# Decoder trunk on eight cores: attention-matrix fold moved behind the B gate, stores on twelve semaphores, launch loads reordered, and convolution band matrices rebuilt in every pass instead of stored and reloaded

### What does this kernel compute?

```python
def mixer_block(u, w_in, conv_a_w, conv_b_w, conv_b_bias, ln_b_g, ln_b_b, w_out):
    z = jnp.einsum("bsd,de->bse", u, w_in)
    b_a, c_a, h_a, v_b, g_b = jnp.split(z, [D_A, 2 * D_A, 3 * D_A, 3 * D_A + D_B], axis=-1)
    y_a = b_a * causal_dwconv(c_a * h_a, conv_a_w)              # 3 taps
    glu = v_b * jax.nn.sigmoid(g_b)
    cb = causal_dwconv(glu, conv_b_w) + conv_b_bias             # 31 taps
    y_b = jax.nn.silu(layer_norm(cb, ln_b_g, ln_b_b))
    y = jnp.concatenate([y_a, y_b], axis=-1)
    return jnp.einsum("bse,ed->bsd", y, w_out)
...
h = x                                                           # (8, 4096, 1024)
for l in range(2):
    h = h + mixer_block(rms_norm(h, norm_mix_g[l]), ...)
    h = h + memory_cross_attention(rms_norm(h, norm_x_g[l]), rms_norm(mem, norm_mem_g[l]), ...)
    h = h + sqrelu_mlp(rms_norm(h, norm_ffn_g[l]), w_up[l], w_down[l])
return rms_norm(h, final_g)
```

### Which lines change?

- Fold of layer 0 runs behind the second B gate instead of between the convolution and the first B gate; its loads stand behind those of the B gate and the second taps in the ring's order, and the stores of its results behind the transfers of y. The sums of the channel norm are put into the second taps of pass 0.
- The band tiles are built from the taps in all eight passes (nine on VectorE, two on GpSimd), never stored and never loaded; the taps' table is fetched anew for each pass. Where VectorE builds them is changed: seven within the gates, one before and one after the last step of the taps.
- Stores rotate over 12 semaphores instead of 4.
- At the launch x's first half is loaded first, all by SyncE's queue, then the vectors, x's second half and the taps' table; the first weights wait for parts of x.

```diff
@@ -34,6 +34,9 @@
 NT = (NG + GC - 1) // GC
 BD = (2, 4, 6)
 BP = (7, 9)
+NST = 12
+BANDS_AT = ({(0, 3): (0,), (1, 0): (1, 2), (1, 1): (3,), (1, 2): (4,), (1, 3): (5, 6)},
+            {(0, 2): (0,), (0, 3): (1,), (1, 0): (2,), (1, 1): (3,), (1, 2): (4,), (1, 3): (5, 6)})
 RING = 10
 SLOT = 2048
 NLAG = NM * PH
@@ -146,12 +149,12 @@
         l = n % nlayers
         b = l * NWB_L
         seq += [weight(n, nlayers, c) for c in (C_G, C_V, C_G + 1, C_V + 1, C_C, C_H)]
-        seq += [("c", l * NT + i) if n < nlayers else ("b", b + W_CONV + i) for i in range(NT)]
+        seq += [("c", l * NT + i) for i in range(NT)]
+        seq += [weight(n, nlayers, c) for c in (C_B, C_C + 1, C_H + 1, C_B + 1)]
         if n == 0:
             for hd in range(4):
                 seq += kv(0, hd) + (prod(0, hd - 1) if hd else [])
             seq += prod(0, 3)
-        seq += [weight(n, nlayers, c) for c in (C_B, C_C + 1, C_H + 1, C_B + 1)]
         seq += [weight(n, nlayers, C_OUT + i) for i in range(4)]
         seq += [("b", b + W_AQ + i) for i in range(4)]
         seq += [("b", b + W_VW + i) for i in range(4)]
...
@@ -291,7 +293,7 @@
         mld = [signal(f"mld{i}", 16) for i in range(2)]
         od = [signal(f"od{i}", 16) for i in range(8)]
         xs = [signal(f"xs{i}", 16) for i in range(2)]
-        st = [signal(f"st{i}", 16) for i in range(4)]
+        st = [signal(f"st{i}", 16) for i in range(NST)]
         gout = [signal(f"gout{j}", 16) for j in range(4)]
         gin = [signal(f"gin{j}", 16) for j in range(4)]
         yout = [signal(f"yout{j}", 16) for j in range(4)]
@@ -341,31 +343,31 @@
             saved_at.update({l * NW_L + c: place_of[("f", l * NW_L + c)][1] for l in range(1, nlayers) for c in range(C_K)})
 
         def stored(kind, cid):
-            return st[store_at[(kind, cid)] % 4]
+            return st[store_at[(kind, cid)] % NST]
 
         def slot_free(q, p):
 
             kind, cid = seq[p - RING]
             if kind != "s":
                 q.wait_ge(full, *freed[p - RING])
-            if kind in "cs" or (kind == "f" and saved_at.get(cid) == p - RING):
+            if kind == "s" or (kind == "f" and saved_at.get(cid) == p - RING):
                 q.wait_ge(stored(kind, cid), kind, cid)
 
-        def build_band(q, l, cc):
-
-            p = place_of[("c", l * NT + cc)][0]
+        def build_band(q, n, cc):
+
+            p = place_of[("c", n % nlayers * NT + cc)][n // nlayers]
             if p >= RING:
                 slot_free(q, p)
-            q.wait_ge(lagd, l)
+            q.wait_ge(lagd, n)
             q.wait_ge(vld, 0)
             x = (min(GC * (cc + 1), NG) - GC * cc) * NLAG
             q.e.tensor_tensor(out=slots[p % RING].full[:, 0:x * CH].rearrange("p (x c) -> p x c", c=CH),
                               in0=lagf.full[:, GC * cc * NLAG:GC * cc * NLAG + x].unsqueeze(2).to_broadcast([128, x, CH]),
                               in1=vec.full[:, V_DIAG:V_DIAG + CH].unsqueeze(1).to_broadcast([128, x, CH]),
-                              op=ALU.mult).then_inc((bandp if cc in BP else band).hit(l, cc), 1)
-
-        def wait_band(q, l, cc):
-            q.wait_ge(bandp if cc in BP else band, l, cc)
+                              op=ALU.mult).then_inc((bandp if cc in BP else band).hit(n, cc), 1)
+
+        def wait_band(q, n, cc):
+            q.wait_ge(bandp if cc in BP else band, n, cc)
 
         def pe_program(q):
             e = q.e
@@ -451,6 +453,8 @@
                     for jj in range(2):
                         in_group("C", n, sc, jj, s, 2 * jp + jj)
                         in_group("H", n, sh, jj, s, 2 * jp + jj)
+                        if n == 0 and (jp, s, jj) == (1, 0, 0):
+                            norm_sums(n)
                 free((sc, sh), ("H", n, 1, 2 * jp + 1))
 
             def conv(n):
@@ -464,12 +468,9 @@
                         ps = bank(key)
                     t, gt = g // GC, g % GC
                     if gt == 0:
-                        p = take("c" if n < nlayers else "b", (l * NT if n < nlayers else l * NWB_L + W_CONV) + t)
+                        p = take("c", l * NT + t)
                         tiles.append(p)
-                        if n < nlayers:
-                            wait_band(q, l, t)
-                        else:
-                            q.wait_ge(loaded(p), p)
+                        wait_band(q, n, t)
                     q.wait_ge(gin[g // PH], n)
                     g0 = g * glc.stride
                     for m in range(NM):
@@ -498,7 +499,7 @@
                 for s in range(NS):
                     for jj in range(2):
                         in_group("B", n, p, jj, s, 2 * jp + jj)
-                if jp == 0:
+                if jp == 0 and n:
                     norm_sums(n)
                 free((p,), ("B", n, 1, 2 * jp + 1))
 
@@ -694,11 +695,11 @@
                 if n == 0:
                     mem_norm()
                 conv(n)
-                if n == 0:
-                    fold(0)
                 gate_b(n, 0)
                 taps(n, 1)
                 gate_b(n, 1)
+                if n == 0:
+                    fold(0)
                 attend(n)
                 up(n)
                 down(n)
@@ -950,15 +951,13 @@
                             chan(("R", n + 1, "mix", 0), RA[0], None)
 
             q.wait_ge(ini, "dummy")
-            for i in (1, 3):
-                e.dma_start(out=h[0].r3(2 * i, 2 * i + 2), in_=xT3[:, 2 * i:2 * i + 2, 0:T]).then_inc(xa[i].hit(0), 16)
             touch(AF.Square)
-            q.wait_ge(vld, 0)
             for c in range(8):
                 q.wait_ge(xa[c // 2], 0)
                 square(-1, "N", 0, c, h[0].c(c), RA[0])
             for n in range(NP):
                 if n == 0:
+                    q.wait_ge(vld, 0)
                     chan(("R", 0, "mix", 0), RA[0], None)
                     for c in range(8):
                         q.wait_ge(xa[4 + c // 2], 0)
...
@@ -1048,10 +1047,8 @@
                 for s in range(NS):
                     for j in range(4):
                         gate_out(n, s, j)
-                        if n < nlayers and s:
-                            build_band(q, n, j + 2)
-                        elif 0 < n < nlayers and j >= 2:
-                            build_band(q, n, j - 2)
+                        for cc in BANDS_AT[n > 0].get((s, j), ()):
+                            build_band(q, n, cc)
                         if (s, j) == (0, 1):
                             for c in range(8):
                                 if n == 0:
...
@@ -1097,11 +1093,9 @@
                 taps2(n, 0, 1)
                 taps1(n, 1, 1)
                 taps2(n, 1, 0)
+                build_band(q, n, 8)
                 taps2(n, 1, 1)
-                if n < nlayers:
-                    for cc in range(6, NT):
-                        if cc not in BP:
-                            build_band(q, n, cc)
+                build_band(q, n, 10)
 
             def conv_out(n, cc):
                 key = ("cw", n, cc)
@@ -1329,8 +1323,6 @@
             for l in range(DEPTH):
                 e.memset(gluh[l].full, 0.0).then_inc(ini.hit("gluh", l), 1)
                 e.memset(chh[l].full, 0.0).then_inc(ini.hit("chh", l), 1)
-            for cc in range(2):
-                build_band(q, 0, cc)
             for c in range(8):
                 add_square(-1, "N", 0, c)
             for c in range(8):
...
@@ -1386,8 +1378,8 @@
                 elif p >= 4:
                     for i in range(4):
                         q.wait_ge(xa[4 + i], 0)
-                elif p:
-                    for i in range(2 if p == 1 else 4):
+                else:
+                    for i in range((1, 2, 4, 4)[p]):
                         q.wait_ge(xa[i], 0)
                 slot = slots[p % RING]
                 if kind == "w":
...
@@ -1425,13 +1410,10 @@
                 store_at[(kind, cid)] = len(store_order)
                 store_order.append((kind, cid))
             i = store_at[(kind, cid)]
-            if i >= 4:
-                q.wait_ge(st[i % 4], *store_order[i - 4])
+            if i >= NST:
+                q.wait_ge(st[i % NST], *store_order[i - NST])
             slot = slots[(saved_at[cid] if kind == "f" else place_of[(kind, cid)][0]) % RING].full
-            if kind == "c":
-                m = (min(NG, GC * (cid % NT + 1)) - GC * (cid % NT)) * NM * 128
-                out, src = wbf[cid][:, 0:m], slot[:, 0:m]
-            elif kind == "f":
+            if kind == "f":
                 out, src = wtb[cid // NW_L * C_K + cid % NW_L], slot[:, 0:2048]
             elif cid[1] == "A":
                 l, hd = cid[0], cid[2]
...
@@ -1516,18 +1498,16 @@
                 for c in (C_G, C_V, C_G + 1, C_V + 1):
                     upto(n, c)
                 q.wait_ge(glud, "V", n, 1, 3)
-                if n < nlayers:
-                    build_band(q, n, BP[0])
+                build_band(q, n, BP[0])
                 taps(n, 0)
```

(49 more changed lines are left out.)

### Where does the old version spend its time?

How to read it: one execution, slowest core, us unless ns; L and a number is a source line. 1 busy time by engine, 2 the same in 40 slices (tenths; PEclk the granted TensorE clock), 3 DMA queues, 4 the chain that set the end, 5 groups by cost and what they waited for, 6 DMA issues and landing times.

```text
span 3299.0 us, 50341 instructions; the slowest of 8 cores (3275.2 to 3299.0 us)
## 1 busy us (share of the span) xinstructions
PE 3170.5 (96%) x15954; PEld 1511.6 (46%) x16240; DVE 1765.0 (53%) x2906; ACT 1372.0 (42%) x2772; POOL 313.5 (10%) x448
## 2 busy tenths in 40 slices
PE   6599999899999999999999999999999999999998
PEld 2344544444454444444445444454445444454443
DVE  5566436764358533665446743476444853367433
ACT  3265312664137521465315731266413752157421
POOL 1122111121001000121000200011000100002000
PEclk9899999999999999999999999999999999999999
DMA  7965994657855222766867222253335522152221
GB/s 175 169 146 121 213 213 105 157 114 151 167 166 185 89 77 64 189 170 137 188 185 246 101 90 77 77 166 109 115 122 163 183 90 77 64 161 96 78 77 64
DMA packets 234368, 440.06 MB, mean 133 GB/s; under 512 B 112800, under 2 KB 126368, under 8 KB 233888
## 3 DMA queue, kind: packets, MB, share of 16 engines
q1 hardware_dynamic: 208640, 339.29, 31.7%
q0 software_dynamic: 24928, 96.48, 17.7%
q10 hardware_dynamic: 544, 1.05, 0.1%
HBM read 439.90 MB, written 100.66 MB: 164 GB/s over the span
## 4 chain that ended last, share of the span: by engine, by line
PE 88%; DMA 6%; issue 2%; ACT 2%; DVE 2%; SPq 0%; DVEq 0%; POOL 0%; ACTq 0%; POOLq 0%
PE ps L409 49%; PE ps L676 27%; PE ps L583 6%; DMA ybc<-arena 2%; DMA arena<-wts 1%; PE ps L622 1%; PE ps L476 1%; DMA arena<-xT 1%; ACT arena L836 1%; PE ps L603 1%; DMA wvw<-arena 1%; DMA arena<-ybc 1%; PE ps L515 0%; DVE arena L1237 0%; ACT arena L736 0%
## 5 line engine op out<-in xcount | busy, mean ns | idle before, releaser
L409 PE MATMUL ps<-arena 128*128 128x512 bf16 x8087 | 1801.0, 380 | 17.8 <-DMA arena<-wts 5.4
L409 PEld LDWEIGHTS ps<-arena 128*128 128x128 bf16 x8256 | 805.3, 98 | 974.6 <-issue 20.4
L676 PE MATMUL ps<-arena 128*128 128x512 bf16 x4016 | 883.4, 379 | 4.2
L1285 DVE TENSOR_TENSOR arena<-arena 128x512 bf16<-128x512 f32 x512 | 354.3, 692 | 505.2 <-ACT arena L932 505.2
L676 PEld LDWEIGHTS ps<-arena 128*128 128x128 bf16 x4096 | 400.6, 98 | 482.5
L932 ACT ACTIVATE arena<-ps 128x512 f32<-128x512 f32 x512 | 305.5, 597 | 553.2 <-PE ps L409 545.0
L736 ACT ACTIVATE arena<-arena 128x512 bf16<-128x512 f32 x392 | 239.6, 619 | 684.0 <-DVE arena L1316 679.4
L1027 DVE TENSOR_TENSOR arena<-arena 128x512 f32<-128x512 f32 x392 | 268.5, 689 | 140.5 <-ACT arena L736 138.1
L1314 DVE TENSOR_TENSOR arena<-ps,arena 128x512 f32<-128x512 f32 x128 | 88.5, 691 | 419.7 <-PE ps L676 419.7
L882 ACT ACTIVATE arena<-arena 128x512 bf16<-128x512 f32 x256 | 184.4, 720 | 125.0 <-DVE arena L1237 122.3
L583 PE MATMUL ps<-arena 128*128 128x512 bf16 x992 | 234.5, 379 | 1.7
(11 more groups left out here) (85 smaller groups left out, 1664.5 us busy)
## 6 DMA issues: line engine op xcount, KB each, us to landing
arena<-wtb SPq DMA_DIRECT2D x230, 512.0 KB, 4.7
arena<-wts POOLq DMA_DIRECT2D x170, 512.0 KB, 10.3
arena<-xT SPq DMA_DIRECT2D x78, 512.0 KB, 8.1
wtb<-arena SPq DMA_DIRECT2D x78, 512.0 KB, 10.2
arena<-wbf SPq DMA_DIRECT2D x60, 480.0 KB, 4.9
arena<-waq SPq DMA_DIRECT2D x32, 512.0 KB, 9.1
arena<-wvw SPq DMA_DIRECT2D x32, 512.0 KB, 7.4
outT<-arena SPq DMA_DIRECT2D x32, 512.0 KB, 5.1
```

The source lines that it names most:

```text
L409: ins = e.matmul(ps, lhsT=w3[:, k, jj * 128:(jj + 1) * 128], rhs=rhs(k), start=(k == 0), stop=(k == 7))
L676: ins = e.matmul(ps, lhsT=wk(p, 128)[:, k % 16, :], rhs=part(hid, k, s), start=(k == 0), stop=(k == 31))
L1285: e.tensor_tensor(out=part(hid, cc * 4 + j, s), in0=t.full, in1=t.full, op=ALU.mult).then_inc(hidd.hit(*key), 1)
```

### How long did it take before?

| | before |
|---|---|
| time, median of 3 runs | 3296.15 us (fastest 3295.7) |
| profiled execution: its own time, span of the slowest core | 3300.56 us, 3299.0 us |
| TensorE matmul busy | 3170.5 us (96%) |
| VectorE, ScalarE, GpSimd busy | 1765.0, 1372.0, 313.5 us |
| chain that ended last | 88% TensorE, 6% DMA, 2% issue, 2% ScalarE, 2% VectorE |
| TensorE busy in 0-60, 60-120, 120-180, 180-240 us | 28.4, 45.4, 39.0, 53.6 us |
| granted clock in the same stretches | 0.97, 0.94, 0.89, 0.94 |
| TensorE busy of 1100-1200, 1200-1300 us | 99.5, 99.5 us |
| busy in the lines of `fold` (L515, L532, L545), both layers | 33.9, 18.6, 15.0 us |
| DMA issues of band tiles | 22 stores, 66 loads, 480 KB each |

### What was predicted before the run?

TensorE was taken to bound the kernel, 99.5% busy in quiet stretches, so only its waits could be won: 3296 - 32 - 4 - 2 + 18 = 3276 us, range 3245 to 3306 us.

### Faster or slower?

Run time went up by 0.66%.

| | before | after |
|---|---|---|
| time, median | 3296.4 us | 3322.68 us |
| ratio to before, 95% interval | | 1.0066 [1.0052, 1.0079] |
| span of the profiled execution, slowest core | 3299.0 us | 3321.2 us |
| VectorE, GpSimd busy | 1765.0, 313.5 us | 1905.6, 383.5 us |

The kernel became 22 us slower, 0.66%. The next table divides the time by passes: each length runs from the first matmul of the pass to that of the next, read from the matmul records; medians of the eight cores.

The account below looks back on a forecast made before the run.

Parts of the forecast that it names:

- 32 us won in pass 0: Pass 0: B gate and taps ahead of the fold hide weight loads and the wait for y, and band stores go.
- 4 us at the launch: Launch: without the vectors and taps' table ahead of x, the first matmul, at 24.4 us, comes about 4 us earlier.
- 2 us won in pass 1: Pass 1, which already built bands: the builds' earlier places win 2 us.
- 18 us lost in passes 2 to 7: Passes 2 to 7: rebuilding bands on VectorE loses some 3 us in each of six passes, 18 us.
- the price of the band builds: Passes 2 to 7: nine VectorE builds of 2.15 us add 19 us a pass, losing some 3 us of it.
- the head start of the weights of the fold: Pass 0: fold weights load under about 28 us of B gate and taps; the fold had 36 us of waiting.
- The way to the other side: Late stores leave only 15 us won, six later passes lose 45 us: 3322 us, slower by under 2%.
- The earlier places of the builds should take about half of that away.: Later passes: moving VectorE's builds earlier about halves pass 1's building cost, leaving some 3 us lost per pass.
- my price without the halving: Six later passes: each pays all of pass 1's surplus of 7.5 us, 45 us together.
- 4.2 us of wait: Pass 1 of the kernel before: waiting ahead of the convolution's tiles, taken as the cost of building bands.
- The weights arrive under that work.: Pass 0: fold weights load while TensorE does the B gate and taps, about 28 us of work.
- late stores: Pass 0: two heads' results stored only after y leaves hold slots for fold weights, some 6 us of stall.

### Why was the prediction wrong?

The prediction was 3276 us, 20 us faster: 32 us won in pass 0 and 4 us at the launch, 2 us won in pass 1, 18 us lost in passes 2 to 7. Measured were 22 us slower. By the lengths of the passes (medians of the cores) launch and pass 0 won 7.9 us, pass 1 won 2.4 us, and passes 2 to 7 lost 33.5 us. Two steps failed: the price of the band builds, which put GpSimd's share of them at nothing and let the earlier places halve the rest, and the head start of the weights of the fold, which was worth 28 us on paper and hardly 3 us in the run. The way to the other side that I had named ends at 3322 us, close to what was measured, but by luck: it took 19 us won and 45 us lost, and each is some 11 us too large.

**Main cause of the loss: GpSimd's band builds stop VectorE, in every pass.** The prediction charged VectorE with its own nine builds of 2.15 us a pass and took GpSimd's two as free. They are not: while GpSimd builds a tile (3.5 us when it runs unhindered), VectorE's next build or taps' step stands still. In each pass one build took 5.41 instead of 2.15 us and one step of the taps 3.91 instead of 0.75 us, so over the run the means rose from 2150 to 2556 ns (64 builds, 26 us) and from 748 to 944 ns (128 steps, 25 us): 51 us, 6.4 us a pass. VectorE was then 2 to 3 us late twice in each later pass, for the convolution's tiles and for the sums of the channel norm. With GpSimd's builds cut to 16 elements per partition, pass 5 went from 396.0 to 390.4 us (388.4 before the change), so 5.6 of its 7.6 us are GpSimd's doing and 2.0 us the work that VectorE does itself; with all eleven tiles built by VectorE, 4.3 us more of its own work, to 392.5 us and the kernel from 1.0066 to 0.9996 of the time before. With the bands stored and loaded again in the later passes the kernel took 0.9963 of it. The Trainium skill says in "SBUF — State Buffer", section "Who interferes with whom", that VectorE and GpSimd share a pair of ports as an exclusive lock, and that a VectorE instruction with two inputs in SBUF contends with a GpSimd instruction that reads SBUF. The trace agrees: both operations that were held have two SBUF inputs, and the two of them were stretched by 3.2 us each while GpSimd's build ran.

**"The earlier places of the builds should take about half of that away."** They took nothing away. I took pass 1 of the kernel before, which builds the bands too, as 7.5 us above a later pass by its waits; in length it was 10.0 us above (398.4 against 388.4 us). Of the 9.5 us of waiting for y that I had spread evenly over the six later passes, 6.8 us lay in pass 3 alone. That five of the six passes then lost 7 to 7.6 us looks like my price without the halving, but it is made up differently. With the bands of pass 1 built in the new places and stored again, pass 1 took 398.6 us, so the places won nothing, and the 2.4 us won in pass 1 go with the missing stores. The places move only the order of VectorE's work. In 2150 to 2190 us of pass 5 VectorE was busy 38.5 of 40 us, so what it does earlier it pays for later: the wait left the convolution's seventh tile and came back at its ninth and at the sums. I had also overlooked that GpSimd's builds were already part of pass 1. The page before has the sign of it, a mean of 797 ns for the taps' steps:

```profile
L1074 DVE SCALAR_TENSOR_TENSOR arena<-arena 128x512 f32<-128x512 f32 x128 | 101.4, 797 | 19.4 <-ACT arena L787 12.0
```

Two of these 128 steps took 3.91 us, one in each of the two passes that build, and no build of VectorE was stretched there. After the change one of its builds stands beside GpSimd's first one in every pass, so the new places brought a second hold of 3.2 us.

**The size of a wait.** I took 4.2 us of wait as 4.2 us of loss. On the slowest core pass 5 lost 7.6 us with waits of 4.0 us; the rest is matmuls at half clock behind them (granted clock 0.83 in the mean of two stretches of 10 us, 1.00 there in the kernel before), which cost 3.4 us. So it was on cores 6 and 7; the other six waited 5.5 us and lost 1.7 us at half clock, behind the last wait only. On all eight the matmuls of the norm's sums began 63.6 us into the pass, and the pass took 396.0 us: the half clock in front of the last wait for VectorE only took the place of waiting, and the one behind it was lost. With all bands built by VectorE every core waited 4.1 us in pass 5; five cores stayed at full clock and took 392.5 us, three had one stretch at half clock and took 393.8 to 394.1 us.

**"The weights arrive under that work."** This step and the launch made the forecast too fast by 28 us, the larger of the two errors. I counted 36 us of waiting in the fold and took the B gate and taps, 28 us of TensorE's work put in front of it, as 28 us of head start for the loads. (The 32 us for pass 0 were not added up from their terms: 28 and 5.2 for y less 6 for late stores are 27.) In the medians of the cores the fold with its waits took 54.1 instead of 63.8 us, but the B gate and taps in front of it 35.1 instead of 28.0 us, since the B gate, now right behind the convolution, first waits for VectorE (L1104, 3.5 to 4.8 us on the four cores read) and then runs a while at half clock (granted clock 0.74 in 95 to 108 us on core 2). So of the 28 us less than 3 are left. The loads got little of a head start, because the ring of buffers through which all weights pass has ten slots. GpSimd's queue on core 2 after the change (start, us, issues, idle before and its releaser):

```profile
83.11 3.77 POOL L1405 DMA_DIRECT2D arena<-wts  x7
87.86 0.53 POOL L1405 DMA_DIRECT2D arena<-wts  x1 [0.98 <-PE ps L477]
90.11 1.05 POOL L1405 DMA_DIRECT2D arena<-wts  x2 [1.72 <-PE ps L477]
...
126.59 1.66 POOL L1405 DMA_DIRECT2D arena<-wts  x3 [0.33 <-issue]
...
162.54 0.53 POOL L1405 DMA_DIRECT2D arena<-wts  x1 [24.27 <-DMA waq<-arena]
164.45 2.64 POOL L1405 DMA_DIRECT2D arena<-wts  x5 [1.39 <-DMA wvw<-arena]
```

Ten loads were issued by 91 us, four of them for the B gate and taps themselves; the next at 126.6 us, when the fold had begun, for the slots of the next two held weights of the second taps and the second B gate. One load then stood 24.3 us for a slot whose result was still being stored (`waq`). The fold's last three weights were issued 39 us behind its start, in the kernel before 42 us (132.9 us, the fold starting at 90.5), and they came through DMA engines that were busy for 0.95 of 140 to 200 us. TensorE's timeline of that core:

```profile
125.26 7.15 PE L516 MATMUL ps<-arena 128*128 128x256 bf16 x64
...
170.65 3.32 PE L533 MATMUL ps<-arena 128*128 128x256 bf16 x16 [14.98 <-DMA arena<-wts]
...
183.46 1.89 PE L623 MATMUL ps<-arena 128*128 128x512 bf16 x8 [1.85 <-DMA arena<-wts]
```

With the fold put back in front of the B gate the first score matmul of pass 0, the first step of attention behind fold, B gate and output projection, came at 205.5 instead of 204.8 us: the move won about 1 us, in medians of cores that lie 10 us apart. With half of each fold weight loaded it came 13.4 us earlier, so it is bytes above all that hold the fold up. With two heads' results stored earlier pass 0 was 4.2 us shorter, again with cores 7 to 10 us apart; that is about the size of the 6 us that I had set down for late stores. How much of the rest is ring slots and how much DMA time stays open.

**The launch.** The first matmul came 6.2 us earlier, more than the 4 us forecast, but of this little was kept: the second channel sum then waited 7.0 us for x's second half, where it had waited 4.1, and of launch and pass 0 together 7.9 us are left. With the bands of passes 0 and 1 stored and later loaded again, pass 0 is 4.7 us longer, so the missing stores are more than half of that.

### What carries over to other kernels?

Price work on GpSimd by what it takes from VectorE: look in the two engines' timelines for VectorE operations that are longer than their median while GpSimd works on SBUF, and compare with doing that work on VectorE. TensorE work put in front of a stretch that waits for loads gives no head start when the buffers are full or the DMA engines already busy; look at when the loads are issued, and not only at when they are waited for. A short wait of TensorE costs more than itself where slower matmuls follow it and no later wait takes them up.

### What did the runs show of the hardware?

A GpSimd multiplication of 128x1920 (float32 in, bf16 out) took 3.46 us by itself and held one of VectorE's operations with two inputs in SBUF for 3.2 us, whether a build of 2.15 us or a taps' step of 0.75 us; where it began in the middle of a VectorE build it took 5.11 us. Replacing 16 of them by 16 builds on VectorE left VectorE's busy time for full-width builds nearly unchanged, 170.6 against 162.8 us, and took 25 us off the taps' steps.
